# A decoder block on eight cores: from attention's output on, tokens in two sets of 32 on four column groups

## The edit

Tokens go in two sets of 32, and a product has four column groups of 32 rows, each with a quarter of the output features (256 columns). The second set's `ao` parts stand between steps of the first. `wo` leaves the ring for four buffers of its own, in space that attention's tiles held. PEER's query weights come as two blocks of four chunks, one for each four heads; a unit is 4 heads x 32 tokens. Gathers have 19 slots: 8 of their own, 4 of `wo`, 7 of the ring. A slot's product goes to its set's bank; the first set's last norm is begun while the second's slots come in.

```diff
-LOADS += chunks("co", [0, 1]) + chunks("v") + chunks("co", [2, 3]) + chunks("ao") + chunks("wo", WO_PARTS)
-for unit in range(UNITS):
-    LOADS += chunks(f"p{unit}", range(CHUNKS // 2))
+LOADS += chunks("co", [0, 1]) + chunks("v") + chunks("co", [2, 3]) + chunks("ao") + chunks("wo") + chunks("p0") + chunks("p1")
-RINGED = [load for load in LOADS if load[0] != LATE]
+RINGED = [load for load in LOADS if load[0] not in APART]
-UV_SLOTS = 13
-GSLOTS = UV_SLOTS + RING
+FIRST_SLOTS = 2
+UV_SLOTS = 8
+GSLOTS = UV_SLOTS + CHUNKS + RING
...
@@ sync
+                elif name == "wo":
+                    if part == 0:
+                        sp.wait_ge(px_mm, DC)
...
@@ gpsimd
-                if UV_SLOTS <= s < GSLOTS:
-                    pool.wait_ge(w_used, sec_done(f"p{(s - UV_SLOTS + 1) // 2}"))
+                if UV_SLOTS <= s < UV_SLOTS + CHUNKS:
+                    pool.wait_ge(w_used, sec_done("wo"))
+                elif UV_SLOTS + CHUNKS <= s < GSLOTS:
+                    pool.wait_ge(w_used, sec_done("p0" if P_USE[s - UV_SLOTS - CHUNKS] == 1 else "p1"))
...
@@ scalar
-            for name, dst, b in (("gc", sgc, 3), ("ga", sga, 2)):
-                act.wait_ge(w_used, sec_done(name))
-                act.activation(dst[:], bank[:, b], ACT.Sigmoid).then_inc(gates_out, 1)
+            act.wait_ge(w_used, sec_done("gc"))
+            act.activation(sgc[:], bank[:, 3], ACT.Sigmoid).then_inc(gates_out, 1)
+            act.wait_ge(w_used, sec_done("ga"))
+            for k in range(SETS):
+                for g in range(QUARTERS):
+                    at = g // 2 * OWN + k * TQ
+                    act.activation(sga[at_quarter(g), k], bank[at:at + TQ, 2, g % 2 * QW:(g % 2 + 1) * QW], ACT.Sigmoid)\
+                        .then_inc(gates_out, 1)
...
@@ vector
-            route(0)
-            route(1)
+            mix_set(0)
+            hidden_set(0)
+            route(0)
+            mix_set(1)
+            hidden_set(1)
+            route(1)
...
@@ tensor
+            def by_quarter(b, lhs, w, start, stop):
+                for g in range(QUARTERS):
+                    last = pe.matmul(bank[at_quarter(g), b, 0:QW], lhs, w[:, g * QW:(g + 1) * QW], start=start, stop=stop)
+                return last
...
+            for part in range(CHUNKS):
+                last = attn_out(0, part)
+            last.then_inc(ao_first, 1)
+            attn_out(1, 0)
+            turn_mixed(0)
+            out_projection(0).then_inc(wo_first, 1)
+            attn_out(1, 1)
+            attn_out(1, 2)
+            turn_hidden(0)
+            sum_squares(0)
+            unit_queries(0).then_inc(p_first, 1)
+            attn_out(1, 3).then_inc(w_used, CHUNKS)
+            unit_keys(0)
+            token_rows(0)
+
+            turn_mixed(1)
+            pe.wait_ge(h_ready, 2)
+            out_projection(1).then_inc(w_used, CHUNKS)
+            turn_hidden(1)
+            sum_squares(1)
+            unit_queries(1).then_inc(w_used, CHUNKS)
+            unit_keys(1)
+            token_rows(1)
...
+            unit_queries(2).then_inc(p_first, 1)
+            pe.wait_ge(xd_ready, 4)
+            unit_keys(2)
+            unit_queries(3).then_inc(w_used, CHUNKS)
+            unit_keys(3)
...
-                for half in range(2):
-                    last = pe.matmul(bank[half * OWN:(half + 1) * OWN, 1], w,
-                                     uv_slot(s)[:, D + half * HALF:D + (half + 1) * HALF],
-                                     start=False, stop=s == SLOTS - 1)
-                last.then_inc(y_mm, 1)
+                k = set_of(s)
+                by_quarter(Y_BANKS[k], w, uv_slot(s)[:, D:2 * D], False, s == SLOTS - 1 - (SETS - 1 - k) * TOPK)\
+                    .then_inc(y_mm, 1)
```

More of the change, by code:

```diff
@@ L75 @@
 LATE = "ao"
-KEY_BANKS = (2, 3, 7, 6)
-RINGED = [load for load in LOADS if load[0] != LATE]
+APART = ("ao", "wo")
+DIAG_SET, IDENT_MADE, FOLD_MADE, FOLD4_MADE, PAIR_MADE, ONES_SET, RAMP_SET, EXT_MADE = range(1, 9)
+KEY_BANKS = (7, 1, 3, 0)
+RINGED = [load for load in LOADS if load[0] not in APART]
 RING = 7
@@ L80 @@
 KT = 2 * CHUNKS
+GAP = 32
 KEY_TILE_BANKS = (0, 1, 2, 3, 5, 1, 2, 3)
@@ L261, in decoder_block @@
         act_w = sb("act_w", [P, SLOTS])
[L262 removed]
+        spread = sb("spread", [P, SPREADS, 4, TQ])
         junk_d = sb("junk_d", [P, D], BF16)
[L264 to L266 removed]
+        o_gain = sb("o_gain", [P, SETS, QW])
+        o_sb = sb("o_sb", [P, SETS, QW])
+        xd = sb("xd", [P, SETS, D])
+        uv_first = sb("uv_first", [P, FIRST_SLOTS, 2 * D])
+        gap = sb("gap", [P, GAP])
+        mix_b = sb("mix_b", [P, SETS, QW])
+        mix = sb("mix", [P, SETS, QW])
+        mixT = sb("mixT", [P, SETS, 2, QUARTERS, TQ])
+        hgT = sb("hgT", [P, SETS, 2, QUARTERS, TQ])
+        hg = sb("hg", [P, SETS, QW])
+        pq = sb("pq", [P, 2, P])
+        pqT = sb("pqT", [P, 2, P])
+        uv = sb("uv", [P, UV_SLOTS - FIRST_SLOTS, 2 * D])
         bank = ctx.enter_context(nc.psum_tensor("bank", [P, 8, 512], F32))
@@ L325, in decoder_block @@
         ident = made_sb[:, columns(MADE, "ident")]
-        fold = made_sb[:, columns(MADE, "fold")]
+        fold4 = made_sb[:, columns(MADE, "fold4")]
         pair = made_sb[:, columns(MADE, "pair")]
@@ L347, in chunk_in, with set_of @@
         def chunk_in(name, part):
+            if name == "wo":
+                return wo[:, part]
             return late[:, part] if name == LATE else ring[:, RINGED.index((name, part)) % RING]
-        RING_ORDER = [RINGED.index((f"p{u}", part)) % RING for u in range(UNITS) for part in range(CHUNKS // 2)][1:]
+        P_SLOTS = [RINGED.index((name, part)) % RING for name, part in chunks("p0") + chunks("p1")]
+        P_USE = [1, 1, 1, 3, 3, 3, 3]
         def uv_slot(s):
             n = s % GSLOTS
-            return uv[:, n] if n < UV_SLOTS else ring[:, RING_ORDER[n - UV_SLOTS]]
+            if n < FIRST_SLOTS:
+                return uv_first[:, n]
+            if n < UV_SLOTS:
+                return uv[:, n - FIRST_SLOTS]
+            return wo[:, n - UV_SLOTS] if n < UV_SLOTS + CHUNKS else ring[:, P_SLOTS[n - UV_SLOTS - CHUNKS + 1]]
+        def set_of(s):
+            return s // TOPK % SETS
         def chunk_sem(name, part):
+            if name == "wo":
+                return wo_in[part]
             return late_in[part] if name == LATE else w_in[RINGED.index((name, part)) % RING]
         def landed(name, part):
-            if name == LATE:
+            if name in APART:
                 return chunk_sem(name, part), 16
@@ L394, in decoder_block @@
         GROUPS += [range(s, s + 1) for s in range(SLOTS - 4, SLOTS)]
+        SET_DONE = next(g for g, slots in enumerate(GROUPS) if slots[0] == SLOTS - TOPK + 4)
         group_of = {s: g for g, slots in enumerate(GROUPS) for s in slots}
@@ L458, in _ @@
             pool.wait_ge(x_in[0], 16)
[L459 to L462, removed]
+            for n in range(SETS * QUARTERS):
+                k, g = n // QUARTERS, n % QUARTERS
+                if n:
+                    pool.wait_ge(own_copied, n)
+                pool.tensor_copy(h_sb[at_quarter(g), k], x_sb[k * TQ:(k + 1) * TQ, 0, g * QW:(g + 1) * QW])\
                     .then_inc(own_copied, 1)
-            pool.wait_ge(own_copied, 3)
+            pool.wait_ge(own_copied, SETS * QUARTERS)
             pool.wait_ge(rope_in, 16)
@@ L655, in routing, with x_rows @@
                     act.wait_ge(key_mm, u)
-                copy(pqT[:].rearrange("p c n -> p (c n)"), bank[:, 0, 0:2 * P]).then_inc(pqT_ready, 1)
+                copy(pqT[:].rearrange("p c n -> p (c n)"), bank[:, 5, 0:2 * P]).then_inc(pqT_ready, 1)
+            def x_rows(k):
+                act.wait_ge(xd_mm, 2 * k + 2)
+                for half, b in enumerate(HT_BANKS):
+                    copy(xd[:, k, half * HALF:(half + 1) * HALF], bank[:, b]).then_inc(xd_ready, 1)
             def gates(u):
@@ L666, in gelu, with last_squares @@
                 act.activation(hid[:, slots[0]:slots[-1] + 1], dots[:, slots[0]:slots[-1] + 1], ACT.Gelu,
[L667 to L672, removed]
+                               scale=rs_2[:, set_of(slots[0]):set_of(slots[0]) + 1]).then_inc(gelu_done, 1)
+            def last_squares(k):
+                act.wait_ge(y_mm, SLOTS - (SETS - 1 - k) * TOPK)
+                act.activation(junk_a[:, 0:QW], bank[:, Y_BANKS[k], 0:QW], ACT.Square, accum_out=stat[:, k:k + 1])\
+                    .then_inc(f_sq, 1)
+            spread_rows()
+            mixed_turned(0)
+            mean_root(0)
+            routing(0)
+            x_rows(0)
+            mixed_turned(1)
+            mean_root(1)
+            routing(1)
+            x_rows(1)
+            routing(2)
+            routing(3)
             gates(0)
@@ L864, in _ @@
                 v.tensor_scalar(o_n[:, j], turned(2)[:, j], rs_o[:, j:j + 1], None, ALU.mult).then_inc(o_ready, 1)
-            dve.wait_ge(gates_out, 2)
+            dve.wait_ge(gates_out, 1 + SETS * QUARTERS)
```

(166 more changed lines are left out.)

186 lines of the change are left out of this document (101 added, 85 removed).

## The computation

```python
xn = rms_norm(h, norm1_g[l])
proj = xn @ w_in[l]
cb, cc, cu, q, k, v, g_conv, g_attn = jnp.split(proj, SPLIT_POINTS, axis=-1)
y_conv = short_conv_mixer(cb, cc, cu, conv_w[l], w_out_conv[l])
...
y_attn = diff_attention(q, k, v.reshape(B, S, N_HEADS, V_DIM), lam,
                        attn_subln_g[l], lam_init) @ w_out_attn[l]
mixed = jax.nn.sigmoid(g_conv) * y_conv + jax.nn.sigmoid(g_attn) * y_attn
h = h + mixed @ w_o[l]
h = h + peer_ffn(rms_norm(h, norm2_g[l]), peer_w_q[l], peer_keys1[l], peer_keys2[l],
                 peer_u[l], peer_v[l])
return rms_norm(h, final_norm_g)
...
def peer_ffn(xn, w_q, keys1, keys2, u_tab, v_tab):
    q = (xn @ w_q).reshape(B, S, PEER_HEADS, 2, PEER_HALF)
    s1 = jnp.einsum('bshd,kd->bshk', q[..., 0, :], keys1).astype(jnp.float32)
    s2 = jnp.einsum('bshd,kd->bshk', q[..., 1, :], keys2).astype(jnp.float32)
    t1, i1 = lax.top_k(s1, PEER_TOPK)
    t2, i2 = lax.top_k(s2, PEER_TOPK)
    ...
    experts = e1 * N_KEYS + e2
    gates = jax.nn.softmax(top, axis=-1).astype(xn.dtype)
    ...
        act = jax.nn.gelu(jnp.einsum('btd,bthkd->bthk', xb, u), approximate=False) * gb
        return jnp.einsum('bthk,bthkd->btd', act, v)
```

## The kernel as it stood

| | |
|---|---|
| time, median of 3 runs | 403.2 us (402.37 to 404.69) |
| the profiled execution's own time | 399.82 us |
| its span, slowest core | 397.6 us |
| TensorE busy | 274.4 us (69%) |
| VectorE busy | 194.5 us (49%) |
| ScalarE busy | 92.7 us (23%) |
| GpSimd busy | 78.4 us (20%) |
| moved | 126.66 MB, mean 319 GB/s |
| of it gathered | 67.11 MB |

### One profiled run, no edit

How to read it: one execution, slowest core, us unless ns; L and a number is a source line. 1 busy time by engine, 2 the same in 40 slices (tenths; PEclk the granted TensorE clock), 3 DMA queues, 4 the chain that set the end, 5 groups by cost and what they waited for, 6 DMA issues and landing times.

```text
span 397.6 us, 3671 instructions; the slowest of 8 cores (394.4 to 397.6 us)
## 1 busy us (share of the span) xinstructions
PE 274.4 (69%) x1316; PEld 128.7 (32%) x1316; DVE 194.5 (49%) x478; ACT 92.7 (23%) x170; POOL 78.4 (20%) x93
## 2 busy tenths in 40 slices
PE   5999999999979998898743507145524555325753
PEld 2888253563326774235421102011101111001210
DVE  2628864414571002125939498695344344443444
ACT  3766852420345123000140021110000000000003
POOL 2228000000000000001773604316113331300000
PEclk8799999999999999999985957758566865686589
DMA  6999999999999999779999999999999999999991
GB/s 192 303 324 334 347 336 296 319 335 340 340 338 346 347 347 339 245 238 305 297 329 337 346 344 339 338 345 344 307 336 347 335 339 340 352 341 342 305 346 63
DMA packets 19510, 126.66 MB, mean 319 GB/s; under 512 B 2434, under 2 KB 2562, under 8 KB 5156
## 3 DMA queue, kind: packets, MB, share of 16 engines
q0 software_dynamic: 9504, 67.11, 49.9%
q1 hardware_dynamic: 9268, 58.27, 43.8%
q10 hardware_dynamic: 720, 1.05, 0.9%
HBM read 126.16 MB, written 0.26 MB: 318 GB/s over the span
## 4 chain that ended last, share of the span: by engine, by line
DMA 42%; PE 40%; DVE 9%; issue 4%; ACT 2%; POOL 2%; ACTq 0%; DVEq 0%; POOLq 0%
DMA uv<-in_experts,expert 28%; PE bank L1025 12%; DMA uv<-in_experts,last_rows 12%; PE bank L1046 5%; PE bank L1047 5%; PE bank L1048 5%; PE bank L1312 3%; POOL uv L436 2%; PE bank L1219 2%; PE bank L1041 2%; DMA param_sb<-in_params 2%; PE bank L1079 1%; DVE ms L779 1%; PE bank L1085 1%; PE bank L1082 1%
## 5 line engine op out<-in xcount | busy, mean ns | idle before, releaser
L1312 PE MATMUL bank<-uv,spread 128*64 128x512 f32 x172 | 57.2, 814 | 77.2 <-DVE spread L985 77.2
L436 POOL DMA_INDIRECT uv<-in_experts,expert x41 | 38.8, 947 | 210.4 <-DVE expert L930 145.7
L974 DVE CUSTOM_DVE_ANT_0 junk_d<-uv,bank 128x1024 bf16<-128x1024 f32 x43 | 52.5, 1221 | 49.8 <-DMA uv<-in_experts,expert 46.8
L1312 PEld LDWEIGHTS bank<-uv,spread 128*64 128x64 f32 x172 | 14.8, 185 | 118.6 <-DVE spread L985 91.7
L1312 PE MATMUL bank<-ring,spread 128*64 128x512 f32 x84 | 28.7, 841 | 25.8 <-DVE spread L985 25.8
L1025 PE MATMUL bank<-ring,xT_own 128*64 128x512 f32 x192 | 43.4, 597 | 0.0
L666 ACT ACTIVATE hid<-dots,rs 128x4 f32<-128x4 f32 (+2 forms) x20 | 5.9, 297 | 158.0 <-DVE dots L974 158.0
L974 DVE CUSTOM_DVE_ANT_0 junk_d<-ring,bank 128x1024 bf16<-128x1024 f32 x21 | 25.6, 1221 | 28.6 <-DMA ring<-in_experts,expert 28.3
L436 POOL DMA_INDIRECT ring<-in_experts,expert x21 | 19.9, 947 | 29.0 <-PE bank L1312 25.0
L1312 PEld LDWEIGHTS bank<-ring,spread 128*64 128x64 f32 x84 | 8.0, 192 | 46.4 <-DVE spread L985 29.1
L504 ACT ACTIVATE k_rot<-bank 32x512 f32<-32x512 f32 x32 | 18.9, 590 | 12.9 <-PE bank L1048 9.1
(11 more groups left out here) (222 smaller groups left out, 402.9 us busy)
## 6 DMA issues: line engine op xcount, KB each, us to landing
ring<-in_weights SPq DMA_DIRECT2D x46, 1024.0 KB, 12.8
late<-in_weights SPq DMA_DIRECT2D x4, 1024.0 KB, 21.3
x_sb<-in_x_tok SPq DMA_DIRECT2D x4, 512.0 KB, 16.3
xT_raw<-in_x_rest SPq DMA_DIRECT2D x3, 512.0 KB, 10.4
ring<-in_k_first ACTq DMA_DIRECT2D x4, 256.0 KB, 9.8
ring<-in_weights SPq DMA_DIRECT2D x2, 512.0 KB, 15.0
uv<-in_experts,expert POOLq DMA_INDIRECT x41, 44.7
xT_raw<-in_x_first SPq DMA_DIRECT2D x2, 256.0 KB, 5.6
```

The source lines that it names most:

```text
L436: pool.indirect_dma_start(out=dst, out_offset=None, in_=table, in_offset=bass.IndirectOffsetOnAxis(ap=rows, axis=0)).then_inc(landed, 16)
L974: v.tensor_tensor_reduce(junk_d[:], uv_slot(s)[:, 0:D], xd, 1.0, 0.0, ALU.mult, ALU.add, accum_out=dots[:, s:s + 1]).then_inc(dot_done, 1)
L1312: last = pe.matmul(bank[half * OWN:(half + 1) * OWN, 1], w, uv_slot(s)[:, D + half * HALF:D + (half + 1) * HALF], start=False, stop=s == S ...
```

## A guess before measuring

Transfers were taken to bound the kernel. From 402.9 us before, plus 0.5 to 1 for the later end of the gathers, less 1 for the tail, with 1 us either way for DMA filling: 402.5 us, range 399.0 to 406.5.

## Measured

New time over old: 1.0227, so slower.

The changed kernel took 412.26 us, median of 4 runs (411.84 to 413.05), against 402.9 us (median of 4) for the kernel before on the same chip: a ratio of 1.0227, 95% interval 1.019 to 1.0263. It is slower by 9.4 us. Its profiled execution took 412.41 us; its span on the slowest core was 410.2 us, against 397.6 us.

What follows compares the result with a forecast made beforehand.

Steps and rivals of the forecast that it cites:

- what bounds the kernel: Where the change acts: transfers, 126.66 MB at about 340 GB/s, bound it; engines only decide when a transfer may start.
- the first gap: Transfers before the last attention rows end: DMA dry from near 145 to about 153 us, 8 to 9 instead of 4.3.
- eight small sigmoid operations: Gate's sigmoid at the last rows under attention: they free the space perhaps 1 us later than 151.1 us.
- The first gather starts within 2 us of now: Start of the gathers after the first unit's queries: moves by at most 2 us from the kernel before.
- eight chunks landed near 179.5 us: Weights after the dry stretch: eight chunks must land before the first unit's query product ends, near 179.5 us.
- 2 us of TensorE's work: First unit's query product: 2 us added after the eight chunks land near 179.5 us, against 180.5 us before.
- what a late gather costs: Handover from weights to gathers: the first gather within 2 us of now, only 1 us to spare for DMA filling, 153 to 205.
- the bytes left: Gather stretch: 68 MB left at 188 us, at 338 GB/s, end near 390 us against 389.0.
- TensorE's work of one set: Attention's output: 32 tokens in four groups of 256 columns take 3.6 us, for 7.11 twice with 64 tokens.
- the tail: After the last expert rows: work on 256 columns instead of 512, estimated 1 us less.
- The rival: Slow side: dry stretch over 10 us, late chunk, one gather stall, 407 us; slower by over 0.5% had chance 0.28.
- a late chunk: Slow side: fourth chunk of the second query weights waits for the second set, comes late behind gathers; part of 407 us.

## Review

### Why the prediction was wrong

The main cause of the loss: the change moved the output projection's weights to space that is free only after the last rows under attention. Their loads, and the query weights behind them in the queue, start at 151.9 us instead of from 121.7 us on. With these weights back in the ring and the two sets kept, the kernel took 401.29 us. With one line more, so that their first load again waits for the last rows under attention, that kernel took 412.59 us. The changed kernel took 412.83 us and the kernel before 403.87 us, all on one chip. The wait is shown to be the cause; how its cost divides between the steps below is read from the traces.

- **Right: what bounds the kernel.** I said that transfers bound it and that the engines only decide when one may start. The 3.3 MB fewer that were moved from 145 to 220 us are worth 9.6 us at 345 GB/s; the loss was 9.4.
- **Right: the first gap.** I said dry from 145 us to about 153, 8 to 9 us. Measured: 8.3 us, with 87 and 31 GB/s in the two windows of 5 us from 145 us. I had set 1 us for eight small sigmoid operations; the rows ended at 151.9 instead of 151.1 us.
- **Wrong, and the step that failed: "The first gather starts within 2 us of now".** It started at 192.31 us instead of 185.15, 7.2 us later. Two terms were too small, the landing of the weights and the work behind it.
  - I had eight chunks landed near 179.5 us; the last landed at 182.5. (From 153 us, eight chunks at 3.06 us come to 177.5; the 2 us more in my 179.5 were not derived.) From 153 to 182.5 us the core moved 8.9 MB at 301 GB/s, where I had 8.4 MB at 343: the rates from 155 to 170 us were 290 to 308, and half a MB of the next chunks came in among the eight.
  - I had 2 us of TensorE's work from there to the end of the unit's queries. It was 5.89 us, for the last 40 of that product's 64 matmuls and 16 of attention's output, which stand ahead of the keys. The granted clock was 0.54 of 2.4 GHz in this stretch. At a clock of 1.00, with the weights in time, 64 such matmuls took 3.64 us, so these 56 would have taken about 3.2: the clock cost some 2.7 us (an estimate).
  - Before the clock fell, TensorE had been waiting for weights, chunk by chunk: from 164.7 us on it had pieces of 0.6 to 1.1 us of work (with one longer stretch from 169.9 to 176.3 us) around waits of 1.2 to 2.4 us, and the clock was 0.75 and 0.57 in the windows from 165 and 170 us, 0.61 and 0.70 in those from 180 and 185. The Trainium skill, "TensorE: Matmul & The Clock Gate", section "HAM oscillation — how this bites in real kernels", describes this pattern, a tile's products shorter than the transfer wait for the next operand, and the clock lost in the wait. The trace agrees, with 2.02 us of work in the 5 us from 165 us.
- **Wrong: what a late gather costs.** I let the queue run on until the gathers took over near 188 us. By 190 us every weight but one chunk was in, that chunk had to wait for the second set, and so the core moved 29 GB/s from 190 to 195 us and 229 from 195 to 200: a second gap of 6.3 us that the sum didn't have. Before, query weights were still landing when gathers began. The gap follows from the last point: the first gather moved, and the weights ran out ahead of it.
- **Not accounted for: the bytes left.** I had 68 MB left at 188 us, about what the kernel before had left there (67.3 MB). My own gap, 8 to 9 us instead of 4.3, leaves about 1.4 MB more, or 4 us, unless the rates behind it are better; the sum has no term for it. The changed kernel had 69.3 MB left at 188 us.
- **Half right: TensorE's work of one set.** 3.64 us for a set in four groups was measured with the weights there, against 7.11 us for both sets in two groups, as forecast. The Trainium skill, "TensorE: Matmul & The Clock Gate", section "Part 3: Packing small matmuls — row/col tiling", has a few ns for each further group side by side; the trace agrees, as half of 7.11 is 3.56 us, within 0.1 us. With weights in time the first gather came 27.3 us after the rows, for 34.0 in the trace of the kernel before. Of those 6.7 us only 2.6 us showed in the time (401.29 for 403.87); the windows show transfers running low between the first gather and those behind it, 205 to 280 GB/s from 180 to 200 us. In the changed kernel none of it shows.
- **Wrong: the tail.** I took 1 us off for 256 columns instead of 512. From the start of the last dot product to the end of the span it is 8.6 us in both (397.6 less 389.04, 410.2 less 401.64). The last slot's product takes 1.08 us either way: half the columns, but at a granted clock of 0.50 in the last 10 us, for 0.95 before.
- **The rival was named, too small.** The slow side had a gap over 10 us, a late chunk and a stall for slots: 407 us, itself outside the range. It wasn't the late chunk or the slots; from 200 to 400 us the core moved 332 GB/s, against 335 for before in its last 200 us of gathers.

The same wait cost 11.3 us with two sets, and a ratio of only 1.004 in the kernel before (412.76 us with the wait alone against 411.61, on another chip). The traces suggest why: in the kernel before, the first unit is 2 heads and asks for two chunks of query weights, six with the output projection's, and nothing on TensorE waited for a transfer; its first gather came 34.5 us after the rows, for 34.0 without the wait. With units of 4 heads the first unit asks for all four chunks, eight with the output projection's, and each product of a set is done in half the time. Which of the two matters more was not separated. Loading query weights first isn't enough: with four of them ahead the ratio was 1.0085, and the chain lay in the output projection's weights, 17.4 us from issue to landing.

### What to carry to other kernels

Where transfers bound, follow one number through a change: the bytes that must be in before the work that starts the next stream can be done, and the moment at which their loads may first be issued. Here a buffer that was free late delayed everything behind it in its queue; with the chunks that are wanted last in such buffers, and the early ones in the ring, the loss was gone (401.29 us for 412.83). When a stage is made shorter, ask what keeps the transfers busy in the meantime: here 6.7 us of an engine's time became 2.6 us.

### What was not expected of the hardware

- After a dry stretch the first loads came below the full rate. With two of the four query chunks loaded ahead of the output projection's, the core had been dry (11 GB/s from 160 to 165 us), and the next windows show 311, 288 and 303 GB/s. Four chunks of 1 MB issued in 3.3 us had all landed 18 us after the first issue, where 3.06 us a chunk, the rate of a full queue here, would be 12.2 us. But the core moved 4.8 MB in these 18 us, 0.6 MB more than the four chunks: those behind them were already coming in. At the full rate 4.8 MB are 14 us, so about 4 us are the lower rate; how much of that is the start and how much the neighbours was not separated.
- The core that the profile shows isn't alone in its gaps, but how soon it refills varies: from 190 to 195 us the eight cores of the changed kernel moved between 29 and 280 GB/s, and their spans went from 402.4 to 410.2 us, where the kernel before had 394.4 to 397.6.
- Three chips gave the kernel before 402.9, 411.6 and 403.9 us, and when the rows under attention ended didn't follow that time: at 151.1 and 151.9 us in the two traces of the first chip, at 161.1 to 162.7 on the slow one, at 155.9 to 157.5 on the third, which took only 1 us longer than the first. All six traces of the other two chips have a gap in the transfers that the first chip's lack (134 to 153 GB/s from 60 to 70 us, for 297 and 307), and a granted clock of 0.81 to 0.88 from 20 to 60 us, for 1.00. From 100 to 140 us it was 0.92 to 0.93 on the slow chip and 0.93 to 1.00 on the third. Whether the clock made the gap was not tested.
